# Head of the second layer: half a product before the fifth tile's transposes, and the mixing matrices cleared on GpSimd

## What was changed

Four things are changed. The clears of the two mixing matrices go from VectorE to one GpSimd memset of both (128 x 1024 elements), at the start of each layer's work on GpSimd, in the second layer behind a wait for an earlier product of the first; ScalarE waits for it before it writes them. In the second layer TensorE makes the first half (units 0 to 3) of tile 0's product, then transposes the fifth tile, then makes the second half; the wait for the four sums now stands before the first half. From the sixth tile on, a tile is transposed after that step's product and no longer ahead of it. VectorE splits units 4 to 7 ahead of normalising the sixth tile, and no longer behind it.

```diff
--- before.py
+++ after.py
@@ -223,8 +223,8 @@
         s_one = place("s_one", [P, 512], at=base_u + 34816)
         s_two = place("s_two", [P, 512], at=base_u + 30720)
         kcT = place("kcT", [P, 512], at=base_r)
-        wsT = place("wsT", [P, 4, P], at=base_r + 2048)
-        wsS = place("wsS", [P, 4, P], at=base_r + 4096)
+        ws_both = place("ws_both", [P, 2, 4, P], at=base_r + 2048)
+        wsT, wsS = ws_both[:, 0], ws_both[:, 1]
         vs = place("vs", [KEYS_S, DEC_BATCH, P], at=base_r + 2048)
         bspT = place("bspT", [P, 2, P], at=base_r)
         ident = place("ident", [P, P])
@@ -817,6 +817,9 @@
             for l in range(DEPTH):
                 now["l"] = l
 
+                if l > 0:
+                    pool.wait_ge(pair_done, (l - 1) * PAIRS + HALF * (STAGES - 4) + HALF)
+                nc.gpsimd.memset(ws_both[:], 0.0).then_inc(*ws_zero.tick())
                 for k in range(T + LAG[l] + 2):
                     if k < T:
                         next_power(l, k)
@@ -1099,6 +1102,7 @@
             def mixers():
 
                 act.wait_ge(*prep_T.at("ws"))
+                act.wait_ge(*ws_zero.at(None))
                 bank = ps[:, 7, :].rearrange("p (g n) -> p g n", g=4)
                 nc.scalar.activation(wsT[0:64], bank[0:64], ACT.Copy).then_inc(*ws_done.tick("a"))
                 nc.scalar.activation(wsT[64:128, :, 64:128], bank[64:128, :, 64:128],
@@ -1872,13 +1876,15 @@
                     split((0, 1))
                 for t in range(T + LAG[l]):
                     first = l == 0 and t == 1
+                    if l > 0 and t == HALF:
+                        split(early_splits(l, t))
                     if t + 1 < T and not first:
                         normalise(1, t + 1)
                     if l > 0 and t < HALF:
                         now["l"] = l - 1
                         add_pair(STAGES - 1, t)
                         now["l"] = l
-                    if l > 0:
+                    if l > 0 and t < HALF:
                         split(early_splits(l, t))
                     if t < T:
                         norm_low(1, t)
@@ -1886,9 +1892,6 @@
                         split(early_splits(l, t))
                     if first:
                         normalise(1, t + 1)
-                    if t == 0:
-                        V.memset(wsT[64:128, :, 0:64], 0.0)
-                        V.memset(wsS[:], 0.0).then_inc(*ws_zero.tick())
                     i = t - LAG[l]
                     if i >= 1:
                         gate_norm(i - 1)
@@ -2526,23 +2529,31 @@
                         now["l"] = l - 1
                         pair_product(STAGES - 1, t)
                         now["l"] = l
-                    if l > 0 and t == HALF:
-                        pe.wait_ge(x_added, l * PAIRS)
                     if l > 0 and t == 0:
 
                         pe.wait_ge(x_added, l * PAIRS - HALF)
-                    if t < T:
+                    if t < T and (l == 0 or t < HALF):
                         norm_turn(1, t)
                     i = t - LAG[l]
                     if i >= 3:
                         spatial_mix(i - 3)
                     if i >= 0:
+                        if l > 0 and i == 0:
+
+                            pe.wait_ge(x_added, l * PAIRS)
                         pe.wait_ge(*norm_lo.at((1, i, 1)))
                         if i >= 2:
                             pe.wait_ge(*vg_done.at(i - 2))
-                        ins = rows_by_cols(ps[:, 4 + i % 2, :], i, U_KVG, list(range(KD)))
+                        ks = range(KD)
+                        if l > 0 and i == 0:
+                            rows_by_cols(ps[:, 4 + i % 2, :], i, U_KVG, range(4), sum_of=range(KD))
+                            norm_turn(1, t)
+                            ks = range(4, KD)
+                        ins = rows_by_cols(ps[:, 4 + i % 2, :], i, U_KVG, ks, sum_of=range(KD))
                         if i < TS:
                             ins.then_inc(*kvg_full.tick(i))
+                    if l > 0 and HALF < t < T:
+                        norm_turn(1, t)
                     if i == 0:
                         pe.wait_ge(*gate_in.at("wnat"))
                         for g in range(4):
```

## What the kernel has to compute

```python
def trunk_layer(x, ...):
    h = rms_norm(x, w_norm1)
    proj = jnp.einsum('bsd,de->bse', h, w_in)            # 1024 -> 2048 columns
    a, gc, gb, q, k, v, u, vg = jnp.split(proj, splits, axis=-1)
...
    vg = layer_norm(jax.nn.gelu(vg, approximate=False), ln_g, ln_b)
    y_gmlp = spatial_gating(u, vg, w_s, b_s)             # mixes 128 frames by a masked w_s
...
    x = x + jnp.einsum('bse,ed->bsd', mix, w_out)
    h2 = rms_norm(x, w_norm2)
    ff = jnp.square(jax.nn.relu(jnp.einsum('bsd,df->bsf', h2, w_ff1)))
    x = x + jnp.einsum('bsf,fd->bsd', ff, w_ff2)
    return x, conv_state, k, v, vg
```

## Baseline

| what | before |
|---|---|
| median of 3 runs | 2188.64 us (2186.91 to 2189.88) |
| profiled execution: its own time | 2187.85 us |
| profiled execution: its span | 2185.9 us |
| TensorE busy (PE) | 2154.9 us, 99% of the span |
| VectorE busy (DVE) | 1547.8 us, 71% |
| ScalarE busy (ACT) | 937.1 us, 43% |
| GpSimd busy (POOL) | 113.0 us, 5% |
| granted clock of TensorE | 0.999 |
| chain that ended last | PE 93%; DVE 2%; ACT 2%; issue 1%; DMA 1% |

### Profiler output for the unedited kernel

One profiled execution on the slowest core, in us unless ns is written; L12 is line 12 of the kernel. 1 busy time (PEld: TensorE's weight loads), 2 busy tenths in 40 slices (PEclk: granted clock), 3 DMA queues, 4 the chain that ended last, 5 costly groups with the idle time before them and its releaser, 6 DMA issues.

```text
span 2185.9 us, 34116 instructions
## 1 busy us (share of the span) xinstructions
PE 2154.9 (99%) x13154; PEld 1931.3 (88%) x13154; DVE 1547.8 (71%) x2597; ACT 937.1 (43%) x1951; POOL 113.0 (5%) x205
## 2 busy tenths in 40 slices
PE   7999999999999999999999999999999999999998
PEld 6898788999999988888879977889999998888886
DVE  6424767888787787786863348578878787877768
ACT  5213833455555523323342158244655555223233
POOL 3300001000000000000112000010000000000002
PEclk9999999999999999999999999999999999999999
DMA  5220012345545786636312200223464549846363
GB/s 170 62 54 22 21 49 107 130 169 184 209 178 198 293 307 233 230 116 231 99 45 66 55 11 24 75 97 140 169 216 170 204 182 344 300 174 236 135 227 116
DMA packets 218001, 330.35 MB, mean 151 GB/s; under 512 B 14172, under 2 KB 104576, under 8 KB 217840
## 3 DMA queue, kind: packets, MB, share of 16 engines
q1 hardware_dynamic: 215776, 325.60, 42.2%
q0 software_dynamic: 2064, 2.57, 0.4%
HBM read 212.28 MB, written 115.64 MB: 150 GB/s over the span
## 4 chain that ended last, share of the span: by engine, by line
PE 93%; DVE 2%; ACT 2%; issue 1%; DMA 1%; SPq 0%; POOL 0%; ACTq 0%; DVEq 0%; POOLq 0%
PE ps L2161 30%; PE ps L2163 29%; PE ps L2162 29%; PE ps L2205 1%; PE ps L2333 1%; PE ps L2313 1%; DMA ff_ops<-row_op 0%; PE ps L2255 0%; ACT S L1223 0%; DMA x<-in_x_prompt 0%; PE ps L2267 0%; DVE xn L1430 0%; DVE b_all L1585 0%; PE ps L2290 0%; PE ps L2287 0%
## 5 line engine op out<-in xcount | busy, mean ns | idle before, releaser
L2161 PE MATMUL ps<-h_all,w_hi 128*128 128x288 f32 (+1 forms) x1504 | 471.2, 313 | 1.1 <-DVE q L1719 0.9
L2163 PE MATMUL ps<-h_all,w_lo 128*128 128x288 f32 (+1 forms) x1504 | 470.1, 313 | 0.0
L2162 PE MATMUL ps<-h_all,w_hi 128*128 128x288 f32 (+1 forms) x1504 | 469.5, 312 | 0.0
L2161 PEld LDWEIGHTS ps<-h_all,w_hi 128*128 128x128 f32 x1504 | 282.2, 188 | 3.1 <-issue 1.5
L2162 PEld LDWEIGHTS ps<-h_all,w_hi 128*128 128x128 f32 x1504 | 282.3, 188 | 0.1
L2163 PEld LDWEIGHTS ps<-h_all,w_lo 128*128 128x128 f32 x1504 | 282.2, 188 | 0.0
L2161 PE MATMUL ps<-w_hi,h_all 128*128 128x512 f32 x576 | 231.3, 402 | 1.1 <-DVE x L1567 0.7
L2163 PE MATMUL ps<-w_hi,h_all 128*128 128x512 f32 x576 | 225.4, 391 | 0.0
L2162 PE MATMUL ps<-w_lo,h_all 128*128 128x512 f32 x576 | 225.0, 391 | 0.0
L2162 PE MATMUL ps<-w_lo,ring_all 128*128 128x512 f32 x544 | 211.6, 389 | 0.0
L2161 PE MATMUL ps<-w_hi,ring_all 128*128 128x512 f32 x544 | 211.6, 389 | 0.0
(11 more groups left out here) (249 smaller groups left out, 4085.2 us busy)
## 6 DMA issues: line engine op xcount, KB each, us to landing
ff_ops<-row_op SPq DMA_DIRECT2D x128, 512.0 KB, 3.3
w_raw<-in_w_ff SPq DMA_DIRECT2D x128, 256.0 KB, 3.6
ring_all<-ff_ops SPq DMA_DIRECT2D x32, 1024.0 KB, 8.1
ring<-ff_ops SPq DMA_DIRECT2D x32, 1024.0 KB, 8.6
ff_raw<-q SPq DMA_DIRECT2D x96, 256.0 KB, 3.3
b_all<-in_w_ff SPq DMA_DIRECT2D x24, 1024.0 KB, 12.1
w_raw<-in_w_in SPq DMA_DIRECT2D x60, 256.0 KB, 3.3
ring<-ff_raw SPq DMA_DIRECT2D x12, 1024.0 KB, 5.5
```

Of the source, the lines that this page charges most:

```text
L2161: pe.matmul(out, sh, mh, start=first, stop=False)
L2162: pe.matmul(out, sh, ml, start=False, stop=False)
L2163: return pe.matmul(out, sl, mh, start=False, stop=last)
```

## On the chip

New time over old: 1.0034, so close to no change.

The changed kernel takes 2196.23 us (median of 8 executions, 2193.47 to 2199.02) against 2188.79 us of the kernel before (8 executions, 2186.91 to 2191.66). The ratio is 1.0034 with a 95% interval from 1.0025 to 1.0043: slower, clear of the noise, and outside the range that was given.

The account below looks back on a forecast made before the run. The prediction took the kernel to be bound by TensorE, busy 99% of the span. It summed 2188.64 - 0.9 (second layer's head) - 0.4 (first layer) to about 2187.3 us, range 2185.0 to 2189.3.

Parts of the forecast that it names:

- The step that failed: Second layer's head, behind the fifth tile: TensorE stays busy, so products moved ahead of transposes only permute work, costing nothing.
- Moving the clears off VectorE: Second layer's head: VectorE's queue loses two clears and moves up some 0.9 us, a gain of 0.9 to 1.0 us.
- TensorE's wait of 1.08 us for the last sum: After the fourth tile's transposes TensorE waits for VectorE's last sum into x; forecast to shrink to about 0.2 us.
- the half product: Second layer's head: the reorder alone wins little, since the first product needs the same sum and its wait stays.
- The first layer's 0.4 us: First layer: 0.9 us won if VectorE's clears lie on the chain, none if loads bound it; counted as 0.4.
- The rival named for a slower end: First layer: GpSimd's clear holds up the first tile, adding some 4 us, ending near 2192; slower by over 0.2%: 3%.

## Review

### Why the prediction was wrong

**The main cause.** Transposing the later tiles behind the products made TensorE wait twice for VectorE, 3.15 and 3.22 us. VectorE works its queue in order, and in each step the low part of the step's tile stands ahead of the sum that takes the previous spatial mix (the product of the gate rows with the mixing matrix) out of PSUM. With the tile transposed at the end of the step, that sum came only after the step: before the second wait VectorE stood idle for 6.75 us with the mix long made. TensorE's next mix, which stands at the head of the following step and needs the same PSUM bank, waited for the sum. With the transposes put back ahead of the products, and all else left as changed, the kernel took 2187.98 us; with the transposes left late and only the late tile's low part moved behind the gate rows and the sum in VectorE's order, it took 2187.40 us; with the late transposes alone in the kernel before it took 2200.44 us. The kernel before took 2189.41 us beside these three. The changed kernel takes 2196.23 us against 2188.79 us.

**The step that failed** is the prediction's sentence that behind the fifth tile TensorE "is busy throughout before and after, and moving later products ahead of transposes only permutes work". It looked at TensorE's rows alone, where nothing but order changes. What had to be followed was who waits for the transposes, and what stands behind that in the waiter's queue. The trace of the kernel before has the rows. TensorE's timeline shows a step of the head:

```profile
1128.08 1.04 PE L2205 MATMUL ps<-ident,xn 128*128 128x128 f32 x8
1129.05 0.66 PE L2255 MATMUL ps<-wsT,vn 128*64 128x128 f32 x8
...
1135.23 0.27 PE L2518 MATMUL ps<-ident,kn 128*128 128x128 f32 x1
1135.43 0.66 PE L2255 MATMUL ps<-wsT,vn 128*64 128x128 f32 x8
```

and VectorE's shows what it does with that tile:

```profile
1129.86 1.29 DVE L1436 TENSOR_TENSOR h_all<-ps,h_all 128x512 fp32r<-128x512 f32 x2
...
1131.98 0.42 DVE L1853 TENSOR_TENSOR ygT<-ps,bspT 128x256 f32<-128x256 f32 x1
```

From the transposes at 1128.08 to the end of the sum at 1132.40 are 4.3 us, and the next mix is at 1135.43: 3.0 us to spare, because the product lies between. Put the transposes behind the product, and the product no longer lies between. Of the 4.3 us TensorE then works through about 1.1 us, the transposes themselves and a key transpose, and waits for the other 3.2 us. It arises only where a step both has a tile to transpose and is followed by a mix that has one before it, which are the last two tiles: two waits, as measured.

**The rest of the loss** goes with the clock, in part by inference. The two waits are 6.37 us. The head's stage from the second tile's transposes to the seventh tile's mix won 1.60 us where the transposes were put back early (72.73 us against 74.33 us before). So 4.8 us should be lost, and the stage of the changed kernel's first trace was indeed 4.88 us longer; but the medians differ by 7.4 us. Behind such a wait TensorE can fall to half its clock: with the late transposes alone the granted clock had a mean of 0.58 in a window behind the first wait and of 0.50 in one behind the second, and the stage lost 4.66 us beyond the waits (85.35 - 74.33 - 6.36). Of two traces of the changed kernel one has no drop (its stage 79.21 us), the other one drop (80.78 us, 1.57 us more). That the 2.7 us between 4.8 and 7.4 us are drops in the other executions is inferred: their mean clocks are 0.996 to 0.998, against 0.999 in the trace without one, and 0.998 to 0.999 in every run without the waits. The Trainium skill (TensorE: Matmul & The Clock Gate, "HAM oscillation — how this bites in real kernels") says that gaps in which TensorE idles between bursts can throttle it again, so that the next burst starts at the lower clock. Of the six waits of 3.1 to 3.2 us the traces agree with that for one, the second of the late transposes alone, where the mix behind it took 1.12 us in place of 0.66. Behind two the burst began at full clock and fell within about 1 us, and behind three the clock stayed at 1.00.

**What the prediction had right.** Moving the clears off VectorE was forecast to win 0.9 us in the second layer's head. With that part alone the stage was 1.08 us shorter, TensorE's wait of 1.08 us for the last sum became 0.18 us as forecast, and the kernel took 2187.91 us against 2189.41 us (95% interval of the ratio 0.9979 to 0.9997). Of the half product the prediction said that it alone wins little. Together with VectorE's earlier split of the last four weight units, which was not in the sum, it took another 0.52 us off the stage (73.25 to 72.73 us, one trace each). Which of the two did that was not run apart, and the kernel's time does not show it (2187.98 against 2187.91 us). The low parts of those four units run as one row from 1102.30 in the changed kernel, with a wait of 0.18 us for ScalarE in place of 0.32.

**The first layer's 0.4 us**, counted between 0.9 us and nothing, were nothing as far as the trace shows. VectorE's clears there, from 17.76 to 18.67 us in the kernel before, ended no wait of TensorE, which had no idle time around them (us; busy and instructions of TensorE, its weight loads, VectorE, ScalarE, GpSimd; granted clock, DMA share, GB/s):

```profile
16.00:20.00 4.00, 4.00 (x14) 3.17 (x13) 3.74 (x8) 3.89 (x7) 0.74 (x2) 1.00 1.07 292
```

From 20 to 24 us it was busy throughout as well. The busy time of the first 40 us is too coarse for 0.4 us: 27.82 us against 27.84, and from 27.68 to 28.17 us over all seven traces.

**The rival named for a slower end** was GpSimd's clear ahead of the first inverse root. It was to take several times 0.75 us; it took 0.98 us and held up nothing. GpSimd's timeline of the changed kernel:

```profile
3.43 0.98 POOL L822 MEMSET ws_both<- 128x1024 f32 x1
5.75 0.19 POOL L800 TENSOR_SCALAR ms<-ss 128x1 f32<-128x1 f32 x1 [1.34 <-ACT squares L925]
```

It ends 1.34 us before ScalarE releases the next operation. The strongest way to the slower side was another one, and the prediction did not look for it among the waits that the reorder creates.

### What to carry to other kernels

When an operation is moved later on the bottleneck engine, follow its result through the other engines' queues: an engine that waits for it stops with all that stands behind it, as VectorE did here for 6.75 us, and something there may be what the bottleneck needs next. Compare the length of that way (here 4.3 us) with the work that still lies between (here a product of 5.5 us before, nothing after). If the move is wanted all the same, move the waiter's other work ahead of the wait: with that the changed kernel took 2187.40 us in place of 2196.23 us. Price a new wait of TensorE with the clock behind it as well, which here cost between nothing and 4.7 us beside 6.4 us of waiting.

### What the runs showed of the hardware

- The clock's drop is not certain. Six waits of TensorE between 3.15 and 3.22 us, in three traces of two kernels and at the same two places of the code, were followed by half the clock in three cases (1.57 us lost with one drop, 4.66 us with two) and by full clock in three. The half clock set in with the burst behind the wait in one case and up to about 1 us into it in the other two. The spread of the times does not tell such a kernel from another: 2193.47 to 2199.02 us over eight executions of the changed kernel, 2186.91 to 2191.66 us over eight of the kernel before.
- The view of the granted clock misses the kernel's start: in the first product matmuls are 0.43 us apart, as behind a drop, until 16.9 us in one trace and until 19.9 us in another, and the window from 16 to 20 us has 1.00 in both.
- GpSimd cleared 128 x 1024 float32 in 0.95 to 0.99 us, as fast per element as VectorE, which took 0.48 us for 128 x 512.
